# Fourier sums folded a second time, merge gates and heads 6 and 7 placed otherwise, and the last down projection cut in two halves

**Profiler page.** How to read it: one execution, slowest core, us unless ns; L and a number is a source line. 1 busy time by engine, 2 the same in 40 slices (tenths; PEclk the granted TensorE clock), 3 DMA queues, 4 the chain that set the end, 5 groups by cost and what they waited for, 6 DMA issues and landing times.

```text
span 1082.4 us, 14344 instructions; the slowest of 8 cores (1076.0 to 1082.4 us)
## 1 busy us (share of the span) xinstructions
PE 995.3 (92%) x4892; PEld 449.9 (42%) x4892; DVE 536.9 (50%) x699; ACT 495.7 (46%) x672; POOL 160.0 (15%) x166
## 2 busy tenths in 40 slices
PE   2589999999999888898999999999999999999995
PEld 0334443444444333343444444444444444444442
DVE  5588544787878594545547742124212421233123
ACT  3375563988898797512444453103310331023201
POOL 4011200552255100107071001000000000000000
PEclk9589999999999899898999999999999999999998
DMA  9975003547554430494243999911020102001201
GB/s 228 189 233 125 11 12 48 71 57 98 69 65 63 55 48 16 60 204 172 71 164 64 196 208 154 214 21 78 1 78 1 65 14 79 1 20 59 79 1 78
DMA packets 21495, 93.81 MB, mean 87 GB/s; under 512 B 2481, under 2 KB 5169, under 8 KB 13874
## 3 DMA queue, kind: packets, MB, share of 16 engines
q0 software_dynamic: 12960, 45.09, 27.8%
q1 hardware_dynamic: 8466, 47.81, 12.3%
HBM read 121.20 MB, written 16.78 MB: 127 GB/s over the span
## 4 chain that ended last, share of the span: by engine, by line
PE 75%; DMA 7%; DVE 7%; issue 5%; ACT 3%; POOL 1%; DVEq 0%; SPq 0%; ACTq 0%; POOLq 0%
PE bank L603 20%; PE bank L588 20%; PE bank L509 5%; PE bank L490 4%; PE bank L563 4%; PE bank L412 3%; PE bank L533 3%; PE bank L475 3%; DMA wma<-wma 3%; DMA xp<-x 2%; PE bank L393 2%; PE bank L424 2%; PE bank L498 2%; PE bank L550 1%; PE bank L457 1%
## 5 line engine op out<-in xcount | busy, mean ns | idle before, releaser
L588 PE MATMUL bank<-hT,w_s 128*128 128x512 bf16 x1024 | 222.3, 379 | 0.0
L603 PE MATMUL bank<-hid,w_s 128*128 128x512 bf16 x1024 | 221.7, 379 | 0.0
L588 PEld LDWEIGHTS bank<-hT,w_s 128*128 128x128 bf16 x1024 | 100.2, 98 | 122.2 <-issue 2.3
L603 PEld LDWEIGHTS bank<-hid,w_s 128*128 128x128 bf16 x1024 | 100.2, 98 | 120.8
L877 ACT ACTIVATE hid<-bank 128x512 bf16<-128x512 f32 x128 | 76.3, 596 | 133.4 <-PE bank L588 133.2
L1206 DVE TENSOR_TENSOR hid<-hid 128x512 bf16<-128x512 bf16 x128 | 53.6, 424 | 141.4 <-ACT hid L877 141.4
L1410 POOL TENSOR_SCALAR dg<-identf_s,vecs 128x128 bf16<-128x128 f32 x32 | 66.9, 2103 | 28.3 <-PE bank L424 28.3
L563 PE MATMUL bank<-mg,wout_s 128*128 128x512 bf16 x256 | 59.2, 388 | 10.0 <-DVE xp L1181 8.8
L490 PE MATMUL bank<-hT,wg_s 128*128 128x512 bf16 x256 | 61.5, 386 | 5.5 <-ACT g2b L827 3.9
L533 PE MATMUL bank<-hT,wg_s 128*128 128x512 bf16 x256 | 59.2, 392 | 5.9 <-ACT g L843 5.9
L412 PE MATMUL bank<-hT,wx 128*128 128x512 bf16 x256 | 57.5, 379 | 0.0
(11 more groups left out here) (153 smaller groups left out, 1248.5 us busy)
## 6 DMA issues: line engine op xcount, KB each, us to landing
w_s<-w POOLq DMA_DIRECT2D x16, 1024.0 KB, 28.4
xb<-x SPq DMA_DIRECT2D x8, 1024.0 KB, 11.5
wmb_s<-wmb POOLq DMA_DIRECT2D x16, 512.0 KB, 7.5
xp<-x SPq DMA_DIRECT2D x8, 1024.0 KB, 9.1
x_scr<-xp SPq DMA_DIRECT2D x8, 1024.0 KB, 10.6
wma<-wma POOLq DMA_DIRECT2D x4, 1024.0 KB, 20.4
x2a<-x_scr SPq DMA_DIRECT2D x4, 1024.0 KB, 5.3
x2b<-x_scr SPq DMA_DIRECT2D x4, 1024.0 KB, 8.2
```

What stands on the lines that cost most here:

```text
L588: ins = e.matmul(banks[W1B[i % 4]][:], lhsT=w1[:, ff, k, :], rhs=hT[:, b, k, :], start=k == 0, stop=k == 7)
L603: ins = e.matmul(banks[W2B[i % 3]][:], lhsT=w2[:, j, f, :], rhs=hid[:, f, :], start=f == 0, stop=f == 31)
```

**Old kernel.**

| what | value |
|---|---|
| median of 3 runs | 1085.23 us |
| lowest of 3 runs | 1084.09 us |
| the profiled execution's own time | 1083.89 us |
| its span (slowest core; the cores lie between 1076.0 and 1082.4) | 1082.4 us |
| TensorE matmul busy | 995.3 us, 92% of the span |
| VectorE, ScalarE, GpSimd busy | 536.9, 495.7, 160.0 us |
| share of the chain that ended last: TensorE, DMA, VectorE, issue, ScalarE | 75%, 7%, 7%, 5%, 3% |
| granted TensorE clock, mean of the slowest core | 0.971 |
| TensorE waits on the reload of x in `out_proj` (VectorE line 1181 last) | 8.8 us, longest 6.2 |
| TensorE waits on the tanh of the first merge gate (ScalarE line 843) | 5.9 us, longest 4.0 |
| TensorE waits on the tanh of the second merge gate (ScalarE line 827) | 3.9 us, longest 3.5 |

**Computes.**

```
h = modulate(rms_norm(x + pos))
ux, uy, uf, ug = split(h @ w_in)          # 1024, 1024, 512, 2 x 1024 columns
xc = depthwise_conv(ux)                    # 4 taps
y_lru = scan forward + scan backward of (xc, gates r and i), 8 heads of 128 channels
y_a = (y_lru * gelu(uy)) @ w_lru_out
y_b = real(fft2(uf over positions x 128 channels, 4 groups)) @ w_f_out
x = x + gt1 * ((sigmoid(ug1) * y_a + sigmoid(ug2) * y_b) @ w_out)
x = x + gt2 * (square(relu(modulate(rms_norm(x)) @ w1)) @ w2)
out = rms_norm(x)
```

**Modification.** The folded Fourier input is folded again, position t with 1024-t, into separate inputs for even and odd outputs, so `seq_dft` has four cosine and four sine matmuls for each output and half of the tables; VectorE makes the second fold (`quad`) before the channel sums, and the outputs are written with a stride of two. `seq_dft` 0, 1, 6 and 7 stand between other matmuls. `gate2(7, 0)` and `gate2(7, 1)` move to the end of head 6, `in_y(7, b)` between the gate matmuls of head 7, and `gate1` of blocks 0 and 1 goes round six banks. ScalarE takes its steps of head 7 in another order, and scan(7, 0) comes ahead of the second scaling. `gate1` of blocks 2 and 3 comes ahead of `out_proj` of blocks 0 and 1. The `down` groups of a block after the last full one, `down(4, j)`, and the end of the kernel work on 256 columns at a time.

```diff
-G1S = (0, 1, 4, 5, 6, 7, 2, 3)
+G1S = (4, 5, 6, 7, 0, 1, 2, 3)
+G1B = (4, 5, 0, 1, 2, 3)
+PART = (slice(0, 512), slice(0, 512), slice(0, 512), slice(0, 256), slice(256, 512))
...
+    el = [at("el%d" % g, [128, 512], F32, R2 + (56 + 2 * g) * KB) for g in range(4)]
+    ol = [at("ol%d" % g, [128, 512], F32, R2 + (64 + 2 * g) * KB) for g in range(4)]
+    eh = [at("eh%d" % g, [128, 512], F32, R1 + (16 + 2 * g) * KB) for g in range(4)]
+    oh = [at("oh%d" % g, [128, 512], F32, R1 + (24 + 2 * g) * KB) for g in range(4)]
...
+        if h == 6:
+            piece4("g2", 7, range(2))
...
+    def g1_bank(i):
+        return banks[G1B[i % 6] if i < 16 else 4 + i % 2]
...
         def seq_dft(n):
-            g, kb = n // 2, n % 2
+
+            g, par = n // 2, n % 2
             e.wait_ge(a_p, n) if n > 0 else e.wait_ge(a_z, 8)
-            if kb == 0 and g > 0:
-                e.wait_ge(a_ny, g)
             if n == 0:
                 e.wait_ge(v_z, 8)
                 e.wait_ge(d_tab[0], 16)
                 e.wait_ge(d_tab[1], 16)
-            for i in range(8):
-                e.matmul(banks[6][:], lhsT=Z[:, i, g, 0:128], rhs=ctab[:, kb, i, :], start=i == 0, stop=False)
-            e.wait_ge(a_zm, 1)
-            e.matmul(banks[6][:], lhsT=zmid[0:1, g * 128:(g + 1) * 128], rhs=odd[0:1, kb * 512:(kb + 1) * 512],
-                     start=False, stop=True).then_inc(pe_p, 1)
+            for i in range(4):
+                ins = e.matmul(banks[6][:], lhsT=Z[:, 4 * par + i, g, 0:128], rhs=ctab[:, par, i, :], start=i == 0,
+                               stop=par == 1 and i == 3)
+            if par == 0:
+                e.wait_ge(a_zm, 1)
+                ins = e.matmul(banks[6][:], lhsT=zmid[0:1, g * 128:(g + 1) * 128], rhs=midrow[0:1, :], start=False, stop=True)
+            ins.then_inc(pe_p, 1)
             if n > 0:
                 e.wait_ge(v_yf, 2 * n)
-            for i in range(8):
-                ins = e.matmul(banks[7][:], lhsT=Z[:, i, g, 128:256], rhs=stab[:, kb, i, :], start=i == 0, stop=i == 7)
+            for i in range(4):
+                ins = e.matmul(banks[7][:], lhsT=Z[:, 4 * par + i, g, 128:256], rhs=stab[:, par, i, :], start=i == 0,
+                               stop=i == 3)
             ins.then_inc(pe_q, 1)
-            if kb == 1:
-                e.wait_ge(a_p, n + 1)
-                for i in range(8):
-                    ins = e.matmul(banks[6][:, 0:1], lhsT=Z[:, i, g, 0:128], rhs=alt[:, 0:1], start=i == 0, stop=i == 7)
-                ins.then_inc(pe_ny, 1)
...
+        def seq_middle():
+
+            e.wait_ge(a_p, 8)
+            for g in range(4):
+                for i in range(4):
+                    e.matmul(banks[6][:, g:g + 1], lhsT=Z[:, i, g, 0:128], rhs=alt[:, 0:1], start=i == 0, stop=False)
+                ins = e.matmul(banks[6][:, g:g + 1], lhsT=zmid[0:1, g * 128:(g + 1) * 128], rhs=midrow[0:1, 0:1],
+                               start=False, stop=True)
+            ins.then_inc(pe_ny, 1)
...
+                if i >= 16:
                     e.wait_ge(a_g1, i - 1)
+                elif i >= 6:
+                    e.wait_ge(a_g1, i - 5)
+                elif i == 2:
+                    e.wait_ge(a_g, 160)
...
                 for b in range(5):
                     conv(1, b)
-                seq_dft(0)
-                seq_dft(1)
+                    if b % 2 == 1:
+                        seq_dft(b // 2)
             elif h < 6:
...
-            else:
-                gate2(7, 0)
-                gate2(7, 1)
...
-                    elif b % 2 == 0:
-                        gate2(7, 2 + b // 2)
+                    else:
+                        in_y(7, b)
...
+                    if h == 0 and b % 2 == 1:
+                        seq_dft(6 + b // 2)
...
             if h == 7:
-                gate1(0, range(4))
+                gate1(0, (0, 1))
+                gate2(7, 2)
+                gate2(7, 3)
+                gate1(0, (2, 3))
             if h != 5:
                 for b in range(4):
                     four_out(h, b)
             mod_rest(h, 2)
+            if h == 6:
+                gate2(7, 0)
+                gate2(7, 1)
         gate1(1, range(4))
         gate1(0, range(4, 8))
         gate1(1, range(4, 8))
         lru_out(0)
+        gate1(2, range(8))
         out_proj(0)
-        gate1(2, range(8))
         lru_out(1)
+        gate1(3, range(8))
         out_proj(1)
-        gate1(3, range(8))
         lru_out(2)
         out_proj(2)
         lru_out(3)
...
                         sum3(b - 1)
             for j in range(8):
                 down(b, j)
-        sum3(3)
+        for j in range(8):
+            down(4, j)
+            if j == 1:
+                sum3(3)
+        sum3(4)
...
+            if h < 7:
+                decay(h, 0)
+                if h == 0:
+                    p_out(0)
+                square(h, 0)
             if h == 0:
-                p_out(0)
                 p_out(1)
-            if h == 7:
-                gate2(7, 0)
-                gate2(7, 1)
             for b in range(5):
                 gates(h, 1, b)
                 if b < 4 and h == 0:
                     p_out(2 + b)
                 elif b < 4 and h < 7:
                     gate2(h, b)
-                elif b < 4 and b % 2 == 0:
-                    gate2(7, 2 + b // 2)
+                elif b < 4:
+                    gelu(7, b)
+            if h == 7:
+                decay(7, 0)
+                gate1(0, (0, 1))
+                square(7, 0)
             decay(h, 1)
+            if h == 0:
+                p_out(6)
             if h == 7:
-                gate1(0, range(4))
+                gate2(7, 2)
+                gate2(7, 3)
+            square(h, 1)
+            if h == 0:
+                p_out(7)
+                e.wait_ge(pe_ny, 1)
+                e.activation(out=yfT[:, :, 1024:1025], in_=banks[6][:, 0:4].rearrange("p (a b) -> p a b", b=1),
+                             func=AF.Identity).then_inc(a_ny, 1)
+            if h == 7:
+                gate1(0, (2, 3))
             root_gate(h, 0)
             root_gate(h, 1)
+            if h == 6:
+                gate2(7, 0)
+                gate2(7, 1)
...
+        gate1(2, range(8))
         for b in range(3):
             squares2(b)
-            if b < 2:
-                gate1(b + 2, range(8))
             norm2(b)
             for k in range(8):
                 modulate2(b, k)
+                if b == 0 and k >= 5:
+                    gate1(3, (k - 5,))
+            if b == 0:
+                gate1(3, range(3, 8))
...
+            first, mirrored = bank[:, 0:1], m[:, at0:at0 + 1]
             if b == 0:
-                e.tensor_tensor(out=umid[:, g:g + 1], in0=bank[:, 0:1], in1=m[:, 1024:1025],
-                                op=ALU.subtract).then_inc(v_umid, 1)
-            e.tensor_tensor(out=ue[g][:, bs], in0=bank[:], in1=back, op=ALU.add).then_inc(v_fold, 1)
-            e.tensor_tensor(out=uo[g][:, bs], in0=bank[:], in1=back, op=ALU.subtract).then_inc(v_fold, 1)
+                e.tensor_tensor(out=ue[g][:, 0:1], in0=first, in1=mirrored, op=ALU.add)
+                e.tensor_tensor(out=ue[g][:, 512:513], in0=first, in1=mirrored, op=ALU.subtract)
+                e.tensor_tensor(out=uo[g][:, 0:1], in0=first, in1=mirrored, op=ALU.subtract)
+            else:
+                e.tensor_tensor(out=uo[g][:, 512:513], in0=first, in1=mirrored, op=ALU.subtract)
+                e.tensor_tensor(out=umid[:, g:g + 1], in0=first, in1=mirrored, op=ALU.add).then_inc(v_umid, 1)
+            e.tensor_tensor(out=(eh if b else el)[g][:], in0=bank[:], in1=back, op=ALU.add).then_inc(v_fold, 1)
+            e.tensor_tensor(out=(oh if b else ol)[g][:], in0=bank[:], in1=back, op=ALU.subtract).then_inc(v_fold, 1)
+
+        def quad(g):
+
+            e.wait_ge(v_fold, 8 + 2 * (g + 1))
+            cos_high = bass.AP(eh[g], 511, [[512, 128], [-1, 511]])
+            sin_high = bass.AP(oh[g], 511, [[512, 128], [-1, 511]])
+            e.tensor_tensor(out=ue[g][:, 1:512], in0=el[g][:, 1:512], in1=cos_high, op=ALU.add).then_inc(v_quad, 1)
+            e.tensor_tensor(out=ue[g][:, 513:1024], in0=el[g][:, 1:512], in1=cos_high, op=ALU.subtract).then_inc(v_quad, 1)
+            e.tensor_tensor(out=uo[g][:, 1:512], in0=ol[g][:, 1:512], in1=sin_high, op=ALU.subtract).then_inc(v_quad, 1)
+            e.tensor_tensor(out=uo[g][:, 513:1024], in0=ol[g][:, 1:512], in1=sin_high, op=ALU.add).then_inc(v_quad, 1)
...
+        quad(0)
         for b in range(5):
             conv_out(0, b)
+            if b == 1:
+                quad(1)
             for n in ZC[b]:
                 if n % 2 == 1:
                     z_out(n)
+        quad(2)
         for b in range(5):
             x_out(1, b)
+            if b == 1:
+                quad(3)
...
+                if h == 7:
+                    scan(7, 0)
                 scale_x(h, 1)
-        scan(7, 0)
...
+            for j in range(8):
```

(179 more changed lines are left out.)

49 lines of the change are left out of this document (15 added, 34 removed).

**After the run.** Change in run time: -1.4%.

| what | before | after |
|---|---|---|
| median | 1084.66 us | 1070.5 us |
| ratio, 95% interval | | 0.9864 [0.985, 0.9877] |
| span of the profiled execution (slowest core) | 1082.4 us | 1068.1 us |
| TensorE matmul busy | 995.3 us | 979.3 us |
| VectorE, ScalarE, GpSimd busy | 536.9, 495.7, 160.0 us | 550.2, 496.7, 166.1 us |

The change made the kernel 1.36% faster, 14 us where 29 were predicted.

What follows compares the result with a forecast made beforehand. TensorE, busy 92% of the span, was taken as the bound. Savings of 7 (Fourier), 21.5 (head 7 and merge) and 3 (tail), 31.5 us, took 1085.2 to about 1054; with two for new waits, 1056 us, range 1047 to 1069.

Steps and rivals of the forecast that it cites:

- The sums get shorter by about 17 us: Fourier sums in head 0: half of the 128 matmuls (30.3 us) go, with some one-row and single-column ones, about 17 us less.
- VectorE's second fold stalls TensorE for 7 us, with 2 us of slow clock: Before and between the channel sums: sixteen more VectorE operations of about 0.7 us stall TensorE about 7 us, plus 2 slow clock.
- One more microsecond for waits on the shared banks: Fourier part: 1 us lost to waits on the shared banks, leaving the Fourier part a net gain of 7 us.
- Head 7 and the merge give 21.5 us: Head 7 and merge: closed gaps and full-rate matmuls save 20 of some 22 us, and 1.5 for a later merge-gate wait.
- The tail gives 3 us: After the last down matmul: half-width steps save about 4 us, 512 half-width matmuls cost about 1 more, net minus 3.
- The other side: Folds delay TensorE 11 us and more, eating the Fourier gain; head 7 and merge only trade waits: about 1088 us; no own chance.

**Why the prediction was wrong.**

The direction was right, and head 7 and the tail came about as forecast. The main cause of the small gain, 14 us instead of 29, is that the halved Fourier sums brought nothing at all: put into the old kernel alone, the Fourier part took 1.0033 times as long [1.0005, 1.0061], a loss of 2 to 4 us where a gain of 7 was forecast. The step that failed there is the 1 us that was put down for all waits other than those on VectorE's folds; it came to 5.7 us with the slow clock behind them. The second cause is a collision of GpSimd and VectorE in the merge that the moved gates made, some 6 us, for which the forecast had no term.

**The sums get shorter by about 17 us: nearly so in work, absent in time.** Without sixty-four of their 128 matmuls the sine and cosine sums took TensorE 16.4 us instead of 30.3, and 19.6 instead of 34.8 with their one-row and single-column matmuls, so 15.2 us less.

**VectorE's second fold stalls TensorE for 7 us, with 2 us of slow clock: nearly right.** The changed kernel without the second fold took 0.9773 of the old kernel's time, against 0.9864 with it, so the fold costs 9.9 us, give or take some 4, and 10.5 in the trace of the stage itself. The waits are 6.2 us on the folds and 2.2 on an eviction behind them. The convolution matmuls behind the first gap run at half rate, 1.71 us for four instead of 0.88, and the granted clock of the stretch is 0.86, where it was 1.00 before: part of it passed at the lower of the two levels. In the old kernel VectorE was busy for 18.2 of 26 us there, but for all of the first 4.1 us, to the end of the first folds; its idle time lay behind that, and the second fold had to be done ahead of them.

**One more microsecond for waits on the shared banks: the step that failed in head 0.** Even without the second fold, the stage from the last full normalisation to the end of head 0 took 85.8 us against 95.3 in the old kernel, 9.5 less and not the 15.2 of the work: the other waits, with the slow clock behind them, cost 5.7 us, not 1. With the 10.5 of the fold the stage became 1.0 us longer. The 5.7 went to hand-overs between TensorE, ScalarE and VectorE, which share head 0 with the sums. TensorE waits 3.9 us for a tanh that stands behind ScalarE's two square roots and their table loads, its next sixteen matmuls run at half rate (5.30 us in the changed kernel and 6.42 without the fold, instead of 3.61), and 1.6 us go to the evictions of the sums; the old kernel waited 0.4 us for the same tanh. Two things came together here. The halved sums cover less of ScalarE's exponential, square and roots, and the change put the evictions of the last sums ahead of the roots, where the old kernel had them behind, so that ScalarE itself is idle for 4.9 us waiting for these sums before it begins the roots. With the roots put ahead, the kernel took 1068.62 us, within the uncertainty of the whole change; one gap of 3.9 us had become three of 2.1, 1.0 and 0.4, and the stage was 1.4 us shorter. So this order is a small part of it, and what the sums gave up was mostly time under which the other engines worked.

**Head 7 and the merge give 21.5 us: 12.9 came.** Head 7 gave 10.5 us: the gaps of 3.5, 4.0 and 1.5 us before its tanh steps went, the matmuls behind them run at the full rate and take 4.7 us less, and 3.5 us of new small gaps came. The merge gave 2.4 instead of the remaining 11. Covering the reload of x with the gates of block 2 works: with both groups of gates put back behind the projections the kernel took 0.9891 of the old one's time, and with only those of block 3 back 0.9816 (1064.36 us), a difference of 8.1 us, and TensorE's wait of 5.2 us on the reload is gone. But moving the gates of block 3 costs 5.2 us (the whole change is at 0.9864, the kernel with them put back at 0.9816). In the new order GpSimd adds the position table to block 3 at 558 to 570 us, while VectorE normalises block 1 and TensorE has only one projection of 64 matmuls in front of the next output projection. Normalisation steps of 0.68 us then take 1.53 to 1.76. With these additions left out the kernel took 1063.07 and 1063.92 us, the waits of 3.6 and 2.2 us fell to 0.9 and 0.5, and no slow clock was left behind them. With the gates of block 3 put back, the additions come 12 us earlier and only one of the eight normalisation steps takes long (1.75 us), so the two experiments agree. The collision was not among the terms of the sum.

**The tail gives 3 us: right.** From the last matmul to the end it is 9.5 us instead of 13.8, and the MLP with its 256 more matmuls is 1.1 us longer, so 3.1 us net. The Trainium skill, TensorE: Matmul & The Clock Gate, section "Wait — 56ns, not 53.3ns?", gives the spacing of matmuls at full clock as the columns over 2.4 GHz plus about 2.5 ns. By that rule 256 columns are an estimated 109 ns, and the trace agrees with 56.2 us for 512 of them, 110 ns each.

**The other side**, that new folds eat the Fourier gain for their whole 11 us while head 7 and the merge only trade their waits for later ones, was nearly right in its first half: the folds took 10 us, and waits on other engines the rest. But the reload of x in the merge was covered after all, and head 7 kept its gain.

Not settled: how much of the wait at the end of head 0 another order could save (the change and the kernel with the roots ahead differ by less than their intervals, and the old order, both roots ahead of both evictions, was not tried with the halved sums), and why the start-up is later by 1.5 us in the mean of the eight cores, on seven of them by 1.0 us or more, after a change that added one-column operations to VectorE's first folds there.

**What to carry to other kernels.**

Work taken from the bounding engine saves time only where no other engine used it as cover, so before halving it, add up what each other engine must do in the same stage and in which order; here 15 us less matmul time in head 0, 10 us of stall behind added VectorE work and 6 us of other waits came to no gain. When matmuls are moved to cover one wait, look at what they covered in their old place and at which instructions of GpSimd and VectorE now fall together. Moving the gates of one block was worth 8.1 us and moving those of the next cost 5.2, so such moves are worth timing one by one.

**What the runs showed of the hardware.**

A VectorE multiplication of two 128x512 float tiles in SBUF took 0.68 us alone. Of the eight of one block in the changed kernel, the three before GpSimd began its additions of 128x512 floats took this long, and the five beside them 1.53 to 1.76 us each; with GpSimd cut to single columns the eight took between 0.683 and 0.693 us. The Trainium skill, SBUF — State Buffer, section "Who interferes with whom", says that a VectorE instruction with two SBUF inputs contends with a GpSimd instruction that reads SBUF, and the two traces agree.
